# VectorE's order inside an expert block: the scaled down product ahead of the next expert's gate and up subtractions

**Trace summary.** The page is one execution under the profiler, slowest core; times in us unless marked ns, Lnnn a source line. Parts: engine busy times, 40 slices in busy tenths (PEclk is TensorE's granted clock), DMA queues, the critical chain, the costliest instruction groups (busy, mean ns, idle before and its releaser), DMA issues.

```text
span 3299.2 us, 61147 instructions
## 1 busy us (share of the span) xinstructions
PE 2907.1 (88%) x13157; PEld 2212.5 (67%) x13158; DVE 2175.2 (66%) x3447; ACT 1703.8 (52%) x2435; POOL 936.1 (28%) x788
## 2 busy tenths in 40 slices
PE   6799888898864999999989989999899999999883
PEld 2355555555533888887867877877788778787772
DVE  1146656565665357677877777777778786677774
ACT  0133323333322356566766666766667676657665
POOL 0001110111113323333433443433433343333241
PEclk8899999999976999999999999999999999999996
DMA  9511111110114668879998999898989988898886
GB/s 367 179 39 51 37 40 38 38 51 26 45 71 134 150 172 254 246 237 289 310 296 287 295 299 289 272 297 268 302 287 282 292 283 252 245 298 280 288 263 229
DMA packets 160691, 690.94 MB, mean 209 GB/s; under 512 B 34097, under 2 KB 35761, under 8 KB 110610
## 3 DMA queue, kind: packets, MB, share of 16 engines
q1 hardware_dynamic: 93634, 500.17, 40.5%
q0 software_dynamic: 66896, 189.34, 25.6%
HBM read 587.54 MB, written 141.19 MB: 221 GB/s over the span
## 4 chain that ended last, share of the span: by engine, by line
PE 52%; DMA 19%; DVE 11%; issue 10%; ACT 3%; DVEq 2%; SPq 1%; POOL 1%; another core or an unknown queue 1%; ACTq 0%; POOLq 0%
DMA acc_tab<-arena,rec 13%; PE PB L1079 11%; PE PB L1081 10%; PE PB L1080 10%; PE PB L992 9%; DMA RAW<-in_w_up_e 4%; PE PB L962 4%; PE PB L950 2%; DVE WS L886 1%; DMA arena<-in_ada_b 1%; ACT WS L577 1%; PE PB L1051 1%; DVE XR L893 1%; PE PB L976 1%; PE PB L1017 1%
## 5 line engine op out<-in xcount | busy, mean ns | idle before, releaser
L886 DVE TENSOR_TENSOR WS<-RAW,WS (+1 forms) x774 | 901.5, 1219 | 97.9 <-ACT WS L577 87.1
L577 ACT CAST WS<-RAW (+1 forms) x774 | 759.9, 1053 | 117.1 <-DMA RAW<-in_w_up_e 64.2
L1079 PE MATMUL PB<-WS,XR 128*128 x1720 | 700.6, 407 | 56.1 <-DVE XR L893 45.8
L483 POOL DMA_INDIRECT acc_tab<-arena,rec x215 | 405.2, 1885 | 1207.9 <-DMA acc_tab<-arena,rec 870.5
L1081 PE MATMUL PB<-WS,XR 128*128 x1720 | 680.5, 396 | 0.0
L1080 PE MATMUL PB<-WS,XR 128*128 x1720 | 678.5, 394 | 0.0
L1079 PEld LDWEIGHTS PB<-WS,XR 128*128 128x128 f32 x1720 | 329.9, 192 | 133.8 <-issue 71.6
L1079 PE MATMUL PB<-WS,HR 128*128 x860 | 359.9, 418 | 37.6 <-DVE HR L920 37.6
L442 POOL DMA_INDIRECT rec_tab<-recs,posi x128 | 123.7, 966 | 885.0 <-DVE recs L742 844.6
L1081 PEld LDWEIGHTS PB<-WS,XR 128*128 128x128 f32 x1720 | 327.7, 191 | 70.1
L1080 PEld LDWEIGHTS PB<-WS,XR 128*128 128x128 f32 x1720 | 328.8, 191 | 62.4
(11 more groups left out here) (238 smaller groups left out, 3275.4 us busy)
## 6 DMA issues: line engine op xcount, KB each, us to landing
RAW<-in_w_gate_e SPq DMA_DIRECT2D x128, 1024.0 KB
RAW<-in_w_up_e SPq DMA_DIRECT2D x128, 1024.0 KB
RAW<-in_w_down_e SPq DMA_DIRECT2D x128, 1024.0 KB
arena<-in_ada_w SPq DMA_DIRECT2D x12, 2048.0 KB, 13.9
arena<-in_x SPq DMA_DIRECT2D x32, 512.0 KB, 3.6
h_tab<-arena SPq DMA_DIRECT2D x17, 512.0 KB, 2.9
acc_tab<-arena SPq DMA_DIRECT2D x16, 512.0 KB, 2.6
out<-fa SPq DMA_DIRECT2D x16, 512.0 KB, 5.1
```

The source lines that it names most:

```text
L483: g.indirect_dma_start(acc_tab, bass.IndirectOffsetOnAxis(ap=rec[:, (n - 1) % UNROLL:(n - 1) % UNROLL + 1], axis=0), ys[(n - 1) % 2], None ...
L577: nc.scalar.copy(to, of).then_inc(s["a_hig" if k < 4 else "a_hid"], 1)
L886: last = V.tensor_tensor(lo, raw, hi, ALU.subtract)
L1079: mm(bank, hi[:, k, :], w(k, 0), start=(k == 0), stop=False)
```

**Timings so far.**

- median of 3 runs: 3315.92 us (3313.57 to 3327.7)
- profiled execution: 3301.34 us, span 3299.2 us
- busy: PE, DVE, ACT, POOL: 2907.1 (88%), 2175.2 (66%), 1703.8 (52%), 936.1 us (28%)
- mean granted TensorE clock: 0.946
- chain that ended last, by engine: PE 52%, DMA 19%, DVE 11%, issue 10%
- of it scatter-adds (`DMA acc_tab<-arena,rec`): 13%
- L886, weights' subtractions: x774, 1219 ns each
- L577, weights' copies on ScalarE: x774, 1053 ns each
- L916, scaling of the down product: x430 (two in a block), 744 ns each
- L483, scatter-adds: x215

**Computes.**

```python
T, D, E, F = 2048, 1024, 128, 256        # tokens, width, experts, hidden width; top 8 experts of 4 groups
wts = wts / wts.sum(-1, keepdims=True) * 2.5
# rows sorted by expert, each expert padded to blocks of 128 rows
def expert_block(tok, rw, e):
    xs = hp[tok]                                                   # 128 x 1024, gathered
    y = (silu(xs @ w_gate_e[e]) * (xs @ w_up_e[e])) @ w_down_e[e]
    return y * rw[:, None]
routed = zeros.at[row_tok].add(y)                                  # scatter-add
out = rmsnorm(x + gate2 * (routed + shared), final_g)
```

**Patch.** In each iteration, VectorE's branch that subtracts the four pieces of the next expert's gate and up weights moves from ahead of the scaling of the down product to behind it. The waits of the scaling (the down product, and the scatter of two blocks earlier) move ahead with it. The branch is taken only in the first block of an expert. Nothing else differs.

```diff
                             v.wait_ge(s["xg_used"], b + 2)
                             rows_lower(b + 1)
-                            with v.If(mg > 0):
-                                lower(mg, range(4), "v_spg")
                             v.wait_ge(s["y_done"], b + 1)
                             v.wait_ge(s["added"], b * 16 + 16)
 
@@
                                 last = V.scalar_tensor_tensor(out=ys[(n - 1) % 2][:, c * 512:(c + 1) * 512], in0=B[4 + c], scalar=rec_w[:, bass.ds(b, 1)],
                                                               in1=G2[:, c * 512:(c + 1) * 512], op0=ALU.mult, op1=ALU.mult)
                             last.then_inc(s["y_v"], 1)
+                            with v.If(mg > 0):
+                                lower(mg, range(4), "v_spg")
                             v.wait_ge(s["hT_a"], b + 1)
                             V.tensor_tensor(hl, B[6][:, 0:F].rearrange("p (a b) -> p a b", a=2), hhf, ALU.subtract).then_inc(s["hT_sb"], 1)
```

**Forecast.** The prediction had TensorE, VectorE and the serial scatter chain at nearly the same pace in the expert stage. Gains of 19 and 8 us less 8 us gave about 19 us less: 3297 us, range 3262 to 3330.

**Effect.** Run time went up by 1.1%.

| | before | changed |
|---|---|---|
| median | 3310.29 us (10 runs, 3270.65 to 3327.7) | 3337.77 us (10 runs, 3322.09 to 3351.27) |
| ratio | | 1.0106, interval 1.0069 to 1.0144 |
| span of the profiled execution | 3299.2 us | 3327.2 us |
| mean granted TensorE clock | 0.946 | 0.947 |

The change made the kernel about 1.1% slower; 19 us less had been forecast. The ratio is the middle one of the ratios of the runs taken in order, one by one; the quotient of the two medians is 1.0083, or 27.5 us. Neither the work nor the clock explains it: the instructions are as many (61147 in each), VectorE is busy for 2173.3 us (2175.2 before), and the granted clock is 0.947 against 0.946.

A forecast was written before the change was run, and what follows sets the result against it.

The forecast's parts named there:

- results that are scaled earlier: GpSimd's scatter chain: results about 4.2 us earlier, 22 waits, 92 us less idle, of which about 19 us count as gain.
- saved waits: VectorE's subtractions: their 0.47 us wait for ScalarE's copies hides behind the scaling, 8 us gained over blocks VectorE bounds.
- a delay of the hidden rows: VectorE, blocks with new weights: hidden rows about 0.3 us later, near 2040.1; 8 us charged over 128 blocks.
- the overlap: Before TensorE's next down product, begun at 2040.24: most of the hidden rows' 0.3 us delay was to fit in slack.
- The idle time: VectorE ahead of the scaling: rows ended at 2033.04, so it idles about 0.8 us for the down product.
- The named way to the other side: Scaling's older-scatter wait, ahead of subtractions, delays weights and hidden rows: 1 us in 40 blocks, 3356 us; slower had 0.15.

**Why the prediction was wrong.**

Forecast were 19 us less: 19 us for results that are scaled earlier, 8 us for saved waits, less 8 us for a delay of the hidden rows. The step that failed is the last one, the overlap: the delay had no slack to hide in and was 0.59 us and not 0.3. The first one failed too: it brought nothing.

**The main cause.** In a block that prepares new weights, VectorE finishes the rows of the next block 0.79 us before TensorE ends the down product. The kernel before used that time for the first subtraction. With the scaling in front, VectorE has to idle until the down product is there, and everything behind it, four subtractions and the low part of the hidden rows, comes later. Hidden rows ended 5.96 us after the down product in the middle block before and 6.55 us after the change. TensorE's next down product waits for them, so its start moved from 6.42 to 7.01 us after the gate and up product began. 84 of 127 such stretches carry this delay, 53.2 us together; before there were two with 0.4 us. Moving only the wait for the down product ahead of the subtractions (and one empty semaphore step with it), with the scaling left behind them, took the kernel to 1.0203 of before. Putting one subtraction of 1.2 us back into the gap, with the scaling still ahead of the other three, brought it to 1.0034 (1.0014 to 1.0054), and with four result buffers to 1.0019 of the old order with four, zero within its error. The whole change cost 1.0106 (1.0069 to 1.0144) with two buffers and 1.0101 with four.

**The idle time was seen, but the slack against it was not there.** The prediction read hidden rows that end at 2039.78 and a matmul that starts at 2040.24 as 0.46 us in which a delay could hide. Those 0.46 us are the handover from one engine to the other. In 127 blocks of the kernel before the distance from the end of the hidden rows to the matmul is never under 0.45 us and 0.48 us in the middle, and after the change it is 0.45 and 0.45. Whether there is slack shows in TensorE's stretch beside that of blocks without new weights, where hidden rows are ready almost 5 us ahead: 6.42 against 6.37 us. TensorE was already going at the pace of the hidden rows, and there was no slack. The Trainium skill, "Perfetto Trace Analysis", section on the DVE / Act engine instruction, says that the reported window ends when the engine pushes its semaphore update and that the update's spread to other engines lies behind it; the trace agrees, with those 0.45 us at least between a VectorE end and the matmul that needed it.

**The delay was too small by the same omission.** The prediction took 0.8 us of idle time less 0.47 us of saved waiting, 0.3 us. The scaling can start only 0.26 us after the down product's end: 0.79 + 0.26 - 0.47 is 0.58 us, and the middle block moved by 0.59. It charged 8 us for the loss where 52.8 us were measured (53.2 less 0.4).

**The gain on the chain of scatters was real and worth nothing.** The results are scaled 4.0 us earlier in the middle block (4.2 us was forecast), GpSimd's waits for results went from 140.8 to 320.8 us since its chain runs ahead, and scatters left the chain that ended last, where they had held 13% of the span. The 19 us taken for this assumed that a shorter path stood behind them. It did not: VectorE's and TensorE's loop was as long, and the share in that chain only told which of two paths of about the same length happened to end last. With four result buffers two orders of VectorE's work took 3313.89 and 3315.01 us, and scatters held 38% of the one's chain, while all transfers together held 6% of the other's. With one subtraction first, the result was 3.4 us earlier, nothing delayed TensorE in the middle block, and no time came back, with two buffers or with four (with four, no wait for a scatter stood against it).

**The saved waits for ScalarE's copies.** The prediction used the 0.47 us of a block twice: as 8 us of gain, and again against the 0.8 us of idle time. In the middle block they are wholly used up there. VectorE's waits for the copies fell from 75.3 to 25.7 us, and besides the short ones some long waits shrank: stretches over 7.2 us went from 21 with 54.3 us to 17 with 43.0 us. These 11 us against the 8 us forecast are likely the scaling done inside such waits. No run isolates this.

**The named way to the other side was the wrong one.** It was the wait for an older scatter in front of the subtractions, 40 us. In the changed kernel that wait cost VectorE about 2 us, and the loss is as large with four buffers. The mechanism exists: with that wait alone moved ahead and the results still scaled late, the kernel took 1.0072 of before (1.0046 to 1.0099). Results scaled early are not enough to prevent it: with one subtraction first they came 3.4 us early, TensorE kept its old pace of 6.42 us, and four waits for an older scatter lengthened their stretches by 10.8 us, most of the 0.34% that this order lost. In the changed kernel the stretches are 0.59 us longer too, which gives the scatters more time; the two were not taken apart.

**Still open.** The 10.8 us are read from one profiled execution. With four buffers no such wait is left and the two orders' medians are 1.1 us apart, but the errors of 1.0034 and 1.0019 overlap, so the times alone do not show that the scatter wait was the rest. The changed kernel also got back about 10 us in places outside the counted stretches, and why is not shown.

**What to carry to other kernels.**

Before an in-order engine's instruction is moved ahead, ask whether its input is ready at that place; a wait moved ahead of independent work costs one for one when what stands behind it feeds the bounding engine (0.59 us later hidden rows, 0.59 us longer stretches here). Leave just enough independent work in front to cover the wait. Slack between a producer's end and a consumer's start is read against the least distance ever seen between the two, and against how long the consumer's stretch is when the producer is far ahead. A share of the chain that ended last is no price where several loops have the same pace.

**What the runs showed of the hardware.**

- A VectorE result reached a TensorE matmul 0.45 us after its reported end at the least. Where VectorE idled for a down product, its scaling started 0.26 us after the down product's modelled end (all 106 such waits put down to TensorE in the changed kernel, from 1180 us on).
- One wait fewer ahead of the scaling shortened this: with the scatter wait moved elsewhere, the scaling started 0.15 us after the down product in nearly all of 51 blocks without new weights.
- An empty semaphore step and a branch behind a wait cost time that they don't cost ahead of it. With both behind the wait for the down product, the first subtraction started 0.66 us after the down product's end where the branch was taken, and the scaling 0.57 us after it where it was not, against 0.26 us with neither. The shares of the branch and of the empty step were not taken apart.
- When an instruction stands behind waits for two semaphores, the profile can name the wrong one: 17 of 21 waits put down to scatters in the changed kernel ended 0.26 us after a down product, and with four buffers 20 of 20.
